# The one-hot matrices of the gate products: from key by token to token by key

### Which function is being tuned?

```python
cidx = si[:, :, 0, :, None] * N_KEYS + si[:, :, 1, None, :]
top_s, pos = lax.top_k(cand.reshape(T, PEER_HEADS, PEER_TOPK * PEER_TOPK), PEER_TOPK)
eidx = jnp.take_along_axis(cidx.reshape(T, PEER_HEADS, PEER_TOPK * PEER_TOPK), pos, axis=-1)
gate = jax.nn.softmax(top_s.astype(jnp.float32), axis=-1).astype(h.dtype)
...
act = jax.nn.gelu(jnp.einsum('cd,ced->ce', xc, u_tab[ic]), approximate=False) * gc
return jnp.einsum('ce,ced->cd', act, v_tab[ic])
```

### What does the change do?

`one_j`, the stationary one-hot matrices, is stored with the key innermost: before, the 128 columns of one token's matrix lay 8 elements (16 bytes) apart, now they lie side by side. The comparison on DVE that writes it now goes token by token: its first operand is the list of keys, read at a step of 8 elements (it lies in the 8-fold copy `iota8`), and its second is the slot's key, held for 128 elements. Before, both operands and the output had the 8 tokens innermost, side by side. `one_i` and its two operations stay as they were.

```diff
-        one_j = half(hr(2 * P * GRP // 2), 2, P, GRP)
+        one_j = half(hr(2 * P * GRP // 2), 2, GRP, P)
...
-                        m = pe.matmul(ps[:, 6 + g % 2, QI * c:QI * c + QI], one_j[:, g % 2, :, c], one_i[g % 2][:, k, :, c],
+                        m = pe.matmul(ps[:, 6 + g % 2, QI * c:QI * c + QI], one_j[:, g % 2, c, :], one_i[g % 2][:, k, :, c],
                                       start=(k == 0), stop=(k == 2))
...
                 col = lambda e, w: slot5[:, e, d, c:c + GRP].unsqueeze(1).to_broadcast([P, w, GRP])
-                V.tensor_tensor(one_j[:, g % 2, :, :], iota8[:, 0, :, :], col(1, P), ALU.is_equal)
+                V.tensor_tensor(one_j[:, g % 2, :, :], iota8[:, 0, :, 0].unsqueeze(1).to_broadcast([P, GRP, P]),
+                                slot5[:, 1, d, c:c + GRP].unsqueeze(2).to_broadcast([P, GRP, P]), ALU.is_equal)
```

### What did one profiled run look like?

How to read it: one execution, slowest core, us unless ns; L and a number is a source line. 1 busy time by engine, 2 the same in 40 slices (tenths; PEclk the granted TensorE clock), 3 DMA queues, 4 the chain that set the end, 5 groups by cost and what they waited for, 6 DMA issues and landing times.

```text
span 2540.0 us, 42518 instructions
## 1 busy us (share of the span) xinstructions
PE 2290.8 (90%) x17474; PEld 1596.0 (63%) x17474; DVE 1772.4 (70%) x3479; ACT 469.8 (18%) x994; POOL 945.6 (37%) x777
## 2 busy tenths in 40 slices
PE   6999978787888879998798799999999999999997
PEld 3555547576666764344588677776776677775664
DVE  2111263265887876776898967898999888875777
ACT  2111233143334311001222110000011000000101
POOL 0000000001455642444410016666655666764653
PEclk9999989788999989999999599999999999999999
DMA  8341120501566764768870059999999999999997
GB/s 322 134 163 65 66 84 2 207 3 60 196 219 200 228 213 154 289 249 300 321 297 27 2 183 347 385 382 407 402 400 352 409 402 395 393 399 411 409 409 304
DMA packets 163932, 646.94 MB, mean 255 GB/s; under 512 B 21063, under 2 KB 21959, under 8 KB 158299
## 3 DMA queue, kind: packets, MB, share of 16 engines
q0 software_dynamic: 110592, 402.70, 42.3%
q1 hardware_dynamic: 53146, 241.52, 24.7%
HBM read 635.50 MB, written 8.65 MB: 254 GB/s over the span
## 4 chain that ended last, share of the span: by engine, by line
PE 60%; DVE 15%; DMA 12%; issue 6%; ACT 4%; POOL 2%; another core or an unknown queue 2%; SPq 0%; DVEq 0%; POOLq 0%; ACTq 0%
DMA arena<-in_peer_v,arena 9%; PE ps L1122 9%; PE ps L1133 8%; PE ps L613 7%; PE ps L1144 5%; PE ps L1098 4%; PE ps L1005 2%; DVE arena L2151 2%; PE ps L1038 2%; PE ps L1063 2%; PE ps L1048 2%; PE ps L617 2%; POOL arena L2331 1%; DMA arena<-in_peer_u,arena 1%
## 5 line engine op out<-in xcount | busy, mean ns | idle before, releaser
L1133 PE MATMUL ps<-arena 128*128 128x512 f32 x1024 | 466.3, 598 | 23.4 <-DVE arena L2190 20.7
L1122 PE MATMUL ps<-arena 128*128 128x256 f32 x2048 | 481.0, 389 | 0.0
L2331 POOL DMA_INDIRECT arena<-in_peer_u,arena x256 | 333.1, 1301 | 355.2 <-DVE arena L1939 189.7
L1122 PEld LDWEIGHTS ps<-arena 128*128 128x128 f32 x2048 | 392.6, 195 | 69.8 <-issue 19.8
L2331 POOL DMA_INDIRECT arena<-in_peer_v,arena x256 | 291.7, 1139 | 214.9 <-DVE arena L2151 148.4
L2319 POOL DMA_INDIRECT arena<-in_peer_u,arena x128 | 172.1, 1344 | 525.1 <-DVE arena L1939 323.9
L2151 DVE SCALAR_TENSOR_TENSOR arena<-arena 128x1024 f32<-128x1024 f32 x252 | 315.1, 1283 | 71.4 <-DMA arena<-in_peer_v,arena 70.0
L1133 PEld LDWEIGHTS ps<-arena 128*128 128x128 f32 x1024 | 194.7, 192 | 222.3 <-issue 212.2
L2146 DVE SCALAR_TENSOR_TENSOR arena<-arena 128x1024 bf16<-128x1024 f32 x256 | 303.0, 1222 | 34.0 <-DMA arena<-in_peer_u,arena 29.0
L1144 PEld LDWEIGHTS ps<-arena 128*128 128x128 bf16 x3072 | 206.2, 157 | 69.5 <-issue 46.4
L1144 PE MATMUL ps<-arena 128*128 128x32 bf16 x3072 | 209.0, 243 | 23.0 <-DVE arena L2183 22.1
(11 more groups left out here) (364 smaller groups left out, 3102.6 us busy)
## 6 DMA issues: line engine op xcount, KB each, us to landing
arena<-in_uT SPq DMA_DIRECT2D x128, 512.0 KB
arena<-in_peer_v SPq DMA_DIRECT2D x128, 512.0 KB
arena<-in_w_ada SPq DMA_DIRECT2D x12, 2048.0 KB, 13.0
arena<-in_peer_wq SPq DMA_DIRECT2D x12, 2048.0 KB, 9.2
arena<-in_w_in SPq DMA_DIRECT2D x6, 2048.0 KB, 8.2
arena<-in_w_out SPq DMA_DIRECT2D x4, 2048.0 KB, 9.5
arena<-in_peer_u,arena POOLq DMA_INDIRECT x384
arena<-in_peer_v,arena POOLq DMA_INDIRECT x384
```

Source lines behind the costliest of these rows:

```text
L1122: m = pe.matmul(ps[:, 4 + i % 2, 0:ND], us[i % UB][:, k, :], hTd[:, k, :], start=(k == 0), stop=(k == KD - 1))
L1133: m = pe.matmul(ps[:, 2 * r + c, :], sgel[:, i % SBUFS, P * r:P * r + P], vs[i % VB][:, 512 * c:512 * c + 512], start=(i == 0), stop=(i == ...
L2331: pool.indirect_dma_start(gring[:, n % RING, :], None, a[("peer_u", "peer_v")[e]][0], bass.IndirectOffsetOnAxis(ap=ids[:, t, m:m + 1], axi ...
```

### How long did it take before?

| | before |
|---|---|
| time, median of 3 runs | 2508.87 us (2508.07 to 2512.51) |
| span of the profiled execution | 2540.0 us |
| TensorE busy | 2290.8 us (90%) |
| DVE busy | 1772.4 us (70%) |
| GpSimd busy | 945.6 us (37%) |
| ScalarE busy | 469.8 us (18%) |
| bytes moved by DMA | 646.94 MB, 255 GB/s over the span |

### What was expected?

DVE was to bound the first 32 groups, TensorE the steps from 1450 to 1650 us, DVE those after; +14, -5 to -12 and +5 to +25 us were summed to about +18, giving 2527 us, range 2504 to 2548.

### What happened to the run time?

Slower: a run takes 3.5% more time than it did.

The changed kernel takes 2594.89 us (median of 4 runs, 2592.94 to 2601.78) beside 2510.05 us of the kernel before: 1.0347 times as long, with a 95% interval of 1.0328 to 1.0365. That is 85 us slower.

A forecast was written before the change was run, and what follows sets the result against it.

The forecast's parts named there:

- the first 32 groups: First 32 gate groups, bound by DVE: +17 us, less up to 3 of waits, so +14 us.
- the dense steps in which DVE becomes the limit: From 1650 us, some 74 groups: DVE becomes the limit, TensorE's gain finds no use, +5 to +25 us.
- the price of the comparison: DVE's changed comparison loses its double rate: 0.53 us more per group, 69 us of DVE work over 128 groups.
- the three terms: First 32 groups +14 us; 1450 to 1650 us -5 to -12; from 1650 us +5 to +25; together about +18.
- the first 22 dense steps: From 1450 to 1650 us, some 22 groups, bound by TensorE with DVE spare: -5 to -12 us.
- TensorE's term: TensorE's 24 products per group, 1.6 us: packed columns guessed to save 20 to 30 ns each, 0.5 to 0.7 us.

### Why was the prediction wrong?

The prediction had the direction (slower), the engine (DVE's comparison) and the two places (the first 32 groups, and the dense steps in which DVE becomes the limit), and it missed the size: 2527 us forecast, at most 2548, and 2594.89 us measured.

**The step that failed is the price of the comparison.** It read: "An innermost operand held or strided costs DVE its double rate", at 0.53 us more per group, from another comparison of this kernel whose operand is held for 16 elements and which needs 2292 ns for 2048. That price was taken for both operands and holds for the held one only. The other operand, the list of keys, is read at a step of 8 bf16 elements, so each element begins 16 bytes after the last, and that costs more than the double rate: the comparison went from 688 to 1982 ns, 1.29 us more per group and 166 us over the kernel, where 69 us were forecast. **This 16-byte step is the main cause of the measured outcome**: with the keys laid side by side, and all else as changed, the comparison took 1218 ns and the kernel 2527.63 us (1.0088 times the kernel before), 67 us less than the changed one. With the step kept and nothing held, it took 1987 ns; with a step of 8 bytes instead of 16, 1220 ns (one run of each kernel, 128 comparisons in each). From these an estimate of two rates: about 1.05 ns per element with an operand held ((2292 - 1218)/1024, from two comparisons of different length), and, if the 144 ns that this leaves as fixed hold here too, about 1.8 ns per element at 16 bytes ((1982 - 144)/1024).

The Trainium skill, "VectorE: DVE Perf Modes", section "What auto-detection actually checks", says that the double rate of such an operation wants every tensor 16 bits wide and at a step of 1 or -1; this case agrees, by 688 against 1218 ns for the held operand. The Trainium skill, "SBUF — State Buffer", section "Specifications (TRN2)", says that the memory has lines of 16 bytes and gives full bandwidth only with at least two accesses per line; the trace agrees for DVE, with 1220 ns at 8 bytes (two elements in 16 bytes) and 1982 ns at 16 (one).

**The rest of the sum, point by point.** The first 32 groups were to cost 17 us more, less up to 3 of waits. The form was right: at 1.29 us per group it would have been 41 less 3, and 36.8 us were measured. With the keys side by side, at 1218 ns, the first comparison stands 84.6 us ahead of `hidden` of the third dense step, against 72.2 us before, which is 12 us where 14 were forecast. In the dense steps DVE was to become the limit, since it had some idle time, but not enough. It did become the limit: from that `hidden` to the last gate product DVE's busy time rose by 110.4 us, its idle time fell from 114.0 to 41.8 us, and the stretch grew by the rest, 38.2 us, while TensorE's waits there for DVE's multiply ahead of `back` grew from 7.1 to 41.1 us. With the keys side by side DVE's busy time rose by 47.1 us, and the stretch grew by 3.7 us. So idle time took nearly all of the first 47 us, and from there to 110 more than half of the additional time lengthened the stretch, though idle time was left.

The kernel with the keys side by side, where the price is the one that was forecast, took 2527.63 us, next to the 2527 of the forecast. That it came so near is partly luck. The middles of the three terms add up to some 20 us, not 18. And in the first 22 dense steps, where TensorE was to gain 5 to 12 us, it gained next to nothing: counted from `hidden` of the third step, DVE's 23rd multiply of the gates begins at 190.3 us before, at 193.0 after the change, and at 189.3 with the keys side by side.

**TensorE's term was too large.** The prediction guessed 20 to 30 ns less per product from packed columns, 0.5 to 0.7 us per group of 24. Its 1.6 us per group came from the first groups, where the granted clock was 0.51 (the level of 1.2 GHz); in the dense steps before, at 0.98 (2.4 GHz), `hidden` begins 1.44 to 1.55 us after a group's first product. With TensorE's packed read alone, and DVE untouched, all 3072 products were busy for 200.4 instead of 209.0 us, 3 ns less each, and the kernel took 0.9982 times the kernel before (0.9962 to 1.0001). The weight load did get shorter (157 to 118 ns in its records), but it wasn't what held the products: the moving operand's 32 columns also lie 16 bytes apart, and the change left them so. With both packed the products took 96.9 us. That a gain of TensorE's would find little use was forecast for the dense steps after the change; it shows even with DVE's part as before, where cutting the products to half left the kernel at 2496.86 us in one run, beside 2500.49 us with the stationary columns alone.

**The loss comes with DVE's comparison.** With the changed comparison, but TensorE reading the stationary columns 16 bytes apart as before, the kernel took 2596.09 us, 1.0366 times the kernel before (1.0327 to 1.0405), the same loss as the whole change. One thing stays open: in the dense steps GpSimd's gathers of the first table became longer together with the comparison (1301 to 1612 ns in the mean), and no run separates what they add. DVE waited 16.0 us for gathered rows there, 30.2 us before, so its direct waits for them did not grow.

### What carries over to other kernels?

A price for a strided operand is taken from a row with the same step in bytes: a held operand, a step of 8 bytes and a step of 16 bytes are different prices. When a layout moves from one engine's liking to another's, count both reads and the write, and look for the copy that is already side by side, or make one: 128 bf16 values written once took 67 of the 85 us back here, though the kernel stayed 21 us behind the one before. And an engine's idle time does not absorb a cost up to its full amount. Of 114.0 us that DVE had idle beside a TensorE that was nearly always busy, 47.1 us of new work lengthened the stretch by 3.7 us, and 110.4 us by 38.2 us.

### What did the runs show of the hardware?

- A 16-byte step in one bf16 input of a two-input DVE operation took 1982 ns for 1024 elements, against 1218 ns side by side and 1220 ns at 8 bytes, each with the other input held. Without anything held the 16-byte step took 1987 ns.
- TensorE's read of a moving operand of 32 bf16 columns also pays for 16 bytes: with the stationary columns packed, a group of 24 products in the dense steps took 1.42 us with the moving columns 16 bytes apart and 0.61 us with them side by side, 59 and 25 ns each, with a granted clock of 0.97 to 1.00 (the level of 2.4 GHz) in both runs' windows there. Steps in between were not tried.
- The weight load's records were 157 ns long in the mean with columns 16 bytes apart and 118 ns side by side, and 98 ns once the moving operand was packed as well, though the load itself was the same.
- GpSimd's gather of the first table took 1301 ns in the mean before, and 1612, 1620 and 1613 ns in the three kernels with the 16-byte comparison, but 1358 and 1382 ns in the two at 1218 and 1220 ns. It goes with DVE's comparison; the reason wasn't tested. It isn't only the two running at the same time: gathers of the first table that overlap no such comparison took 1.30 us in the mean before (204 of 256) and 1.59 us after (144 of 256).
